# Expert rows: gates applied at the evacuation, return to the tokens by a 0/1 matrix in two short products

### Which function is being tuned?

```python
D_MODEL = 1024; SEQ = 256; N_EXPERTS = 8; TOP_K = 2; D_FF_EXPERT = 3584

def swiglu(x, wg, wu, wd):
    return (jax.nn.silu(x @ wg) * (x @ wu)) @ wd

def moe_swiglu(x, router, wg, wu, wd):
    logits = (x @ router).astype(jnp.float32)
    top_v, top_i = lax.top_k(logits, TOP_K)
    top_w = jax.nn.softmax(top_v, axis=-1)
    gates = jnp.sum(jax.nn.one_hot(top_i, N_EXPERTS, dtype=jnp.float32) * top_w[..., None], axis=-2)
    out = jnp.zeros_like(x)
    for e in range(N_EXPERTS):
        out = out + gates[..., e:e + 1] * swiglu(x, wg[e], wu[e], wd[e])
    return out
```

### Which lines change?

ACT's copy of `e_GT` from its bank now also sums each row over the tokens; as a row belongs to one token, the sum `e_gs` is that row's gate. DVE turns `e_GT` into the 0/1 matrix `e_PT` (`places`). When the rows are evacuated, ACT multiplies them by their gate and writes them in float32r (`e_yh`); DVE multiplies the same bank by the gate again and subtracts `e_yh` (`rows_low`, giving `e_yl`). PE then forms `e_PT` times `e_yh` plus `e_PT` times `e_yl` in one bank, both in float32r.

```diff
+    dve[3].append(("rows_low", 0))
     dve[7].append(("add", 0))
     dve[9].append(("add", 1))
...
+    dve[at + 11].append(("places", 0))
...
-                pe.wait_ge(sem("m_y"), 2 * p + 2 * e + 2)
+                pe.wait_ge(sem("m_yl"), 2 * p + 2 * e + 2)
...
                 for half in range(2):
-                    up(mm(psum[b0 + half][:, :], e_GT[:, par, tt * P:(tt + 1) * P], e_y[:, half * W:(half + 1) * W],
-                          start=True, stop=True), "m_comb")
+                    ws, rows_of = slice(half * W, (half + 1) * W), e_PT[:, par, tt * P:(tt + 1) * P]
+                    mm(psum[b0 + half][:, :], rows_of, e_yh[:, ws], start=True, stop=False)
+                    up(mm(psum[b0 + half][:, :], rows_of, e_yl[:, ws], start=False, stop=True), "m_comb")
...
-                            up(copy(e_y[:, half * W:(half + 1) * W], psum[4 + half][:, :]), "m_y")
+                            up(A(e_yh[:, half * W:(half + 1) * W], psum[4 + half][:, :], ACT.Copy,
+                                 scale=e_gs[:, 1 - par:2 - par]), "m_y")
...
-                    up(copy(e_GT[:, par, :], psum[6][:, 0:T]), "m_gt")
+                    up(A(e_GT[:, par, :], psum[6][:, 0:T], ACT.Copy, accum_out=e_gs[:, par:par + 1]), "m_gt")
...
+                def places(g, par):
+
+                    dve.wait_ge(sem("m_gt"), g + 1)
+                    up(TS(e_PT[:, par, :], e_GT[:, par, :], 0.0, None, ALU.is_gt), "m_place")
+
+                def rows_low(e, par):
+                    for half in range(2):
+                        dve.wait_ge(sem("m_y"), 2 * e + 2 * p + half + 1)
+                        ws = slice(half * W, (half + 1) * W)
+                        up(STT(e_yl[:, ws], psum[4 + half][:, :], e_gs[:, par:par + 1], plain(e_yh[:, ws]), ALU.mult,
+                               ALU.subtract), "m_yl")
...
-                up(V.memset(e_GT[:, 1, :], 0.0), "m_zero")
+                up(V.memset(plain(e_PT[:, 1, :]), 0.0), "m_zero")
+                up(V.memset(e_gs[:, 1:2], 0.0), "m_zero")
...
+                places(9 * p, 0)
...
+                rows_low(N_EXP * (p + 1), 1)
                 for tt in range(TT):
                     add(N_EXP * (p + 1), tt, 0 if tt else 6)
```

More of the change, by code:

```diff
@@ L269, in trunk @@
         split = ctx.enter_context(nc.sbuf_tensor("split", [P, 64 * KB], F32R))
-        arena_end = sb("arena_end", 6 * KB)
+        e_PT = sb("arena_end", 6 * KB, F32R)[:, 0:2 * T].rearrange("p (b n) -> p b n", b=2)
         psum = [ctx.enter_context(nc.psum_tensor(f"bank{b}", [P, 512], F32)) for b in range(8)]
@@ L319, in trunk @@
         cur = sm(8)
+        e_gs = sm(2)
         idx8 = sb("idx8", 16, U32)
@@ L417, in trunk @@
         e_h = spare[:, 1024:2048].rearrange("p (b n) -> p b n", b=2)
-        e_y = arena_end[:, 0:1024]
+        e_yh, e_yl = split[:, at + 6144:at + 7168], split[:, at + 7168:at + 8192]
         def plain(ap):
@@ L1032, in combine @@
                 for half in range(2):
-                    up(mm(psum[b0 + half][:, :], e_GT[:, par, tt * P:(tt + 1) * P], e_y[:, half * W:(half + 1) * W],
-                          start=True, stop=True), "m_comb")
+                    ws, rows_of = slice(half * W, (half + 1) * W), e_PT[:, par, tt * P:(tt + 1) * P]
+                    mm(psum[b0 + half][:, :], rows_of, e_yh[:, ws], start=True, stop=False)
+                    up(mm(psum[b0 + half][:, :], rows_of, e_yl[:, ws], start=False, stop=True), "m_comb")
             def experts(p):
-                pe.wait_ge(sem("m_zero"), 2 * p + 2)
+                pe.wait_ge(sem("m_zero"), 3 * p + 3)
                 gather(9 * p, 0)
@@ L2015, in task @@
                         scaled(e + p + 1)
+                    elif what == "rows_low":
+                        rows_low(e, 1 - par)
+                    elif what == "places":
+                        places(e + p + 1, 1 - par)
                     else:
```

### Where does the old version spend its time?

One profiled execution on the slowest core, in us unless ns is written; L12 is line 12 of the kernel. 1 busy time (PEld: TensorE's weight loads), 2 busy tenths in 40 slices (PEclk: granted clock), 3 DMA queues, 4 the chain that ended last, 5 costly groups with the idle time before them and its releaser, 6 DMA issues.

```text
span 2197.4 us, 28005 instructions
## 1 busy us (share of the span) xinstructions
PE 2077.5 (95%) x10284; PEld 1705.1 (78%) x10284; DVE 1497.2 (68%) x1737; ACT 1144.0 (52%) x1362; POOL 116.1 (5%) x124
## 2 busy tenths in 40 slices
PE   8899889989999999889979999999999999999997
PEld 7767777779997767777867878788887878878785
DVE  3334545655554334544649999899998999899996
ACT  2102224444442103324427778777777778777784
POOL 0110230000000110220000000000000000000000
PEclk9999899989999999899979999999999999999999
DMA  8233103535453233103337989899998989989993
GB/s 308 79 137 115 39 1 115 192 115 192 173 196 133 81 135 115 39 1 115 115 144 287 373 325 378 307 362 345 341 380 295 376 324 373 344 323 371 326 376 115
DMA packets 212826, 486.79 MB, mean 222 GB/s; under 512 B 10528, under 2 KB 14752, under 8 KB 212544
## 3 DMA queue, kind: packets, MB, share of 16 engines
q1 hardware_dynamic: 207936, 481.37, 60.5%
q10 hardware_dynamic: 4736, 3.40, 0.5%
HBM read 483.69 MB, written 1.05 MB: 221 GB/s over the span
## 4 chain that ended last, share of the span: by engine, by line
PE 84%; DVE 10%; issue 3%; ACT 2%; POOL 1%; DMA 0%; DVEq 0%; ACTq 0%; POOLq 0%
PE bank L511 9%; PE bank L1084 9%; PE bank L1086 9%; PE bank L1085 9%; PE bank L517 4%; PE bank L1077 4%; PE bank L1079 4%; PE bank L1078 4%; PE bank L799 2%; PE bank L927 2%; PE bank L928 2%; PE bank L929 2%; PE bank L969 2%; PE bank L972 2%; PE bank L971 2%
## 5 line engine op out<-in xcount | busy, mean ns | idle before, releaser
L2037 DVE TENSOR_TENSOR split<-slab,split 128x1024 fp32r<-128x1024 f32 x672 | 804.0, 1223 | 59.5 <-ACT split L1498 33.6
L1498 ACT CAST split<-slab 128x1024 fp32r<-128x1024 f32 x672 | 697.8, 1051 | 164.7 <-PE bank L1086 105.8
L1084 PE MATMUL bank<-split 128*128 128x512 f32 x896 | 364.2, 406 | 10.6 <-DVE split L2037 10.6
L1086 PE MATMUL bank<-split 128*128 128x512 f32 x896 | 353.0, 394 | 0.0
L1085 PE MATMUL bank<-split 128*128 128x512 f32 x896 | 351.6, 392 | 0.0
L1780 DVE TENSOR_TENSOR split<-slab,split 128x1024 fp32r<-128x1024 f32 x138 | 168.1, 1224 | 146.2 <-ACT split L1378 145.5
L1378 ACT CAST split<-slab 128x1024 fp32r<-128x1024 f32 x138 | 144.0, 1050 | 194.3 <-PE bank L929 71.5
L511 PE MATMUL bank<-hT,slab 128*128 128x256 f32 x960 | 216.6, 387 | 0.0
L1084 PEld LDWEIGHTS bank<-split 128*128 128x128 f32 x896 | 169.8, 190 | 49.1 <-DVE split L2037 13.1
L511 PEld LDWEIGHTS bank<-hT,slab 128*128 128x128 f32 x960 | 185.8, 195 | 25.8
L1085 PEld LDWEIGHTS bank<-split 128*128 128x128 f32 x896 | 169.9, 190 | 37.6 <-issue 3.8
(11 more groups left out here) (332 smaller groups left out, 2800.5 us busy)
## 6 DMA issues: line engine op xcount, KB each, us to landing
slab<-in_moe_wg SPq DMA_DIRECT2D x112, 1024.0 KB, 6.1
slab<-in_moe_wu SPq DMA_DIRECT2D x112, 1024.0 KB, 6.3
slab<-in_moe_wd SPq DMA_DIRECT2D x112, 1024.0 KB, 5.9
slab<-in_w_in SPq DMA_DIRECT2D x32, 2048.0 KB, 7.8
slab<-in_w_branch SPq DMA_DIRECT2D x6, 2048.0 KB, 7.9
slab<-in_ffn_wg SPq DMA_DIRECT2D x5, 2048.0 KB, 7.8
slab<-in_ffn_wu SPq DMA_DIRECT2D x5, 2048.0 KB, 7.6
slab<-in_ffn_wd SPq DMA_DIRECT2D x5, 2048.0 KB, 8.7
```

Of the source, the lines that this page charges most:

```text
L1084: mm(out[:, :], e_xh[:, par, kt, :], hi[:, ws], start=kt == 0, stop=False)
L1086: m = mm(out[:, :], e_xh[:, par, kt, :], lo[:, ws], start=False, stop=kt == KT - 1)
L1498: up(copy(ring(i)[0], e_raw[h % RAW][:, (i % 2) * QUARTER:(i % 2 + 1) * QUARTER]), "m_hi")
L2037: up(TTo(lo, e_raw[h % RAW][:, (i % 2) * QUARTER:(i % 2 + 1) * QUARTER], plain(hi), ALU.subtract), "m_lo")
```

### What were the times without the change?

| what | value |
|---|---|
| time, median of 3 runs | 2202.07 us (2201.77 to 2205.93) |
| profiled execution, span (its own time) | 2197.4 us |
| PE busy | 2077.5 us (95%) |
| DVE busy | 1497.2 us (68%) |
| ACT busy | 1144.0 us (52%) |
| chain that ended last | PE 84%, DVE 10%, issue 3%, ACT 2% |
| expert weights read | 3 x 112 transfers of 1024 KB |

### What did the forecast say?

TensorE was taken to bound the expert stage; four experts keeping 0.5 us and four keeping 1.6 gave 8.4 us, the end cancelling, rounded down to 7: 2195 us, between 2187 and 2206.

### Did it help?

Run time stayed within half a per cent, down by 0.38%.

The kernel takes 2191.49 us after the change (median of 5 runs, 2191.02 to 2194.18) against 2201.77 us before (5 runs, 2197.19 to 2205.93). The ratio is 0.9962 with a 95% interval of 0.9948 to 0.9975: faster by 0.25 to 0.52%.

A forecast was written before the change was run, and what follows sets the result against it.

The forecast's parts named there:

- TensorE sets the pace between the turns: Expert stage, steady stretches: TensorE busy for all of 10 us, VectorE a close second at 9.33 to 9.98.
- the shorter products give 1.60 us per expert: Return to the tokens: eight single-pass products take 1.84 us instead of 3.44 for four float32 ones, 1.60 less per expert.
- DVE is late for every second expert only, by 1.1 us: Low halves just after an expert's rows are evacuated: VectorE about 1.1 us late, so 0.5 of 1.6 us remains.
- the others keep the whole gain: Experts that begin after the loop's turn: TensorE itself runs late and slow, so the whole 1.6 us should remain.
- the low clock at the turn: After the loop's turn: TensorE busy 8.20 of 10 us at granted clock 0.83, used as the reason 1.6 us remains.
- The very end cancels: End of the kernel: the shorter products and the added wait for the low halves cancel.
- The other side: After the change VectorE sets the pace: extra 14 us less 7 in idle time, about 2209 us; slower had chance 0.18.

### Why the time came out inside the range, and which steps failed

The forecast was 2195 us, 7 less than before; the time measured in the same runs fell by 10.3 us, from 2201.77 to 2191.49 us, and the ratio's interval stands for 5.5 to 11.4 us. The sign and the size came out. Two of the steps behind them did not: one gave less than forecast and the other, put at nothing, gave more. So it is partly luck that the total came so near.

**The main cause.** The time fell by two gains of about equal size, measured on the expert stage in one profile per kernel. The first is the short products: with everything else of the change already in the kernel they shortened the stage by 10.5 us (1019.9 to 1009.4). The low halves that they need, the part of the gated rows that float32r leaves over, cost VectorE (DVE) time and the stage 5.1 us (made as well: 1014.8 to 1019.9), so 5.4 us are left. The second gain came with the 0/1 matrix, and nobody had meant it: made alone in the kernel before, unused, it shortened the stage by 5.0 us (1019.8 to 1014.8) and the time to 2196.53 us against 2202.27, as TensorE's idle time at the turns of the loop, whose body holds two experts, grew shorter and its clock no longer fell there. The sum is 10.4 us. The three steps are added in this order; in another order their shares may differ.

**TensorE sets the pace between the turns, and the shorter products give 1.60 us per expert: held, as long as DVE has no new work at the head of an expert.** When the low halves were left out of the kernel after, an expert took 124.27 us between two gathers (the products that collect the rows of the next expert, once per expert); in the kernel before with only the 0/1 matrix added it took 125.93. The difference, 1.66 us, is what the short products bring without the low halves; 1.60 us was forecast, from 1.72 us for a group of two float32 products against 0.23 us for one short product. The forecast called a float32 product two passes of the array; the trace lists it as two entries, but each takes 0.43 us at the full clock, nearly two of the short products. The Trainium skill, "FP8 and Floating Point Precision", section "TensorE Precision Notes", has true float32 as four passes through the array; in this trace a float32 product took 0.86 us, half of 1.72, against 0.23, a ratio of 3.7, which is near to that.

**DVE is late for every second expert only, by 1.1 us, and the others keep the whole gain: failed.** The size came out, its reach did not. Of the seven stretches from gather to gather three hold a turn of the loop. In those without a turn the low halves cost 1.10 us (125.37 with them, 124.27 without) and the 0/1 matrix 0.17, so that 0.39 us of 1.66 remained; 0.5 was forecast, though without a working for the 1.1. The experts behind a turn were to keep all of their 1.6, because TensorE runs late and slow there. After the change it does not run slow there, and the low halves cost these experts 0.2 to 0.9 us too, by the stretches that hold a turn, with and without low halves. Between the kernel with only the 0/1 matrix added and the kernel after, these three stretches became 0.49, 0.33 and 0.87 us shorter, 1.7 us together, where three times 1.6, or 4.8, was forecast; the stage's first expert, counted among them, did keep 1.45 us (101.78 to 100.33 us from the stage's start to the first gather, before to after). With the low halves put one quarter later, and the 0/1 matrix later too, the fifth quarter of weights was no longer held up, but the second pair of short products waited 0.78 us for DVE's addition instead, and the time was 2193.0 us. Whether DVE has to be late at all stays open: just ahead of the fourth quarter it stood idle for 1.28 us, most of it with the rows already evacuated, and low halves made there, one quarter earlier, were not tried.

**The turns of the loop: the step that was missing.** The forecast took the low clock at the turn, 0.83 over 10 us, as given, and so put what the change does to it at nothing. In the kernel before TensorE waits 1.80 to 2.45 us at the three turns, and soon after each its clock is granted at 1.2 GHz for a short while: eight weight products take up to 0.43 us instead of 0.23, about 1.5 us per turn. After the change the clock stayed at 2.4 GHz at all three, and the three stretches with a turn between two gathers became 2.1, 2.7 and 2.9 us shorter, 7.6 us of the 10.4. Of these 7.6 us, 5.9 came already with the 0/1 matrix alone (1.61, 2.34 and 1.99 us); the 1.7 above is the rest.

What keeps the clock up was narrowed down, not settled, and the profiles show the turns of one execution of each kernel only. With the short products taken back and DVE's new work kept, it stayed up at all three turns. With nothing but the 0/1 matrix added to the kernel before, it did too, and the kernel became 0.10 to 0.37% faster by added work; over its ten timed runs the median of the mean granted clock was 0.971, over the 13 of the kernel before beside them 0.969. That operation stands ahead of the low part of the last hidden chunk, holds TensorE up for 0.2 us just before the turn, and the idle time at the turn is shorter: 1.52 to 1.93 us over the 12 turns of the four kernels that have it there, with no fall of the clock, against 1.79 to 2.74 us over the 12 turns of the four kernels that have not, with eight falls. It is no rule by length alone: in the kernel after with only this operation moved behind that low part, idle times of 2.07 to 2.55 us passed without a fall, and the kernel took 2192.97 us. What else decides, and how much of that kernel's three turns was chance, stays open.

**The very end cancels: held.** From the start of the last weight product to the end of the profile it is 18.5 us before (2178.9 to 2197.4) and 18.4 after (2172.3 to 2190.7).

**The other side, that DVE sets the pace and the time goes to 2209 us: did not come.** DVE's new work alone, with the float32 products kept, gave 2200.63 us against 2201.85: it cost each expert without a turn 0.91 us, so it is not hidden, but the turns gave that back (3.8 us over the three, against 3.6 us over the four stretches without one).

### What carries over to other kernels?

A gain on the engine that sets the pace has to be followed to the place where the second engine's new work falls: here 1.66 us of TensorE's time per expert met 1.4 us of new work of VectorE at a spot where a chain runs from ScalarE over VectorE to the next product, and 0.39 us was left, though VectorE had stood idle for 1.28 us just before. Read the regular stretches and the turns of a loop apart, and count the same event from round to round in both kernels; the average would have told one story for two causes. Where an engine stands idle for a moment and then runs at a lower granted clock, the price of the pause is the slow products behind it as well, and a small operation just ahead of it was worth about as much here as the work that was meant to be saved was after its cost (5.0 against 5.4 us of the stage).

### What was not expected of the hardware?

An operation of 285 ns that nobody uses made the kernel before faster: 2196.53 against 2202.27 us, ratio 0.9977 (0.9963 to 0.9990), with the granted clock at the turns at 1.00 instead of 0.91.

A pause of TensorE of 1.79 us was followed by a fall of the clock (in the kernel after with low halves and 0/1 matrix later), and one of 2.55 us was not (with the 0/1 matrix alone later). In the kernel before the mean granted clock also tells the runs apart: of 25, the four with a mean granted clock of 0.971 took 2192.08 to 2194.78 us, the other 21 with 0.967 to 0.970 took 2199.91 to 2205.29. The three runs of the kernel after at 0.971 took 2191.02 to 2191.49 us, so at that clock the two kernels lie about 3 us apart. That would fit the 0.39 us per expert that the products bring beside DVE's waits, eight times 3.1 us, but it is not shown: the mean does not say where the clock fell, and in other kernels it does not tell the runs apart. With DVE's new work and the float32 products, four runs at 0.972 took 2197.37 to 2203.04 us.
